# A head's values one unit step later behind the transposed probabilities

## The diff under test

A constant VALUES_LAG = 2 takes the place of the step between a unit's transposes and its head's values. The values, the copy of their result and its square come at step u + 2 instead of u + 1; the mean square of a differential head at u + 3 instead of u + 2, its root and its correction at u + 4 instead of u + 3. The number of steps of the loop stays 20. Nothing else is changed.

```diff
         GLU_AT = 2
+        VALUES_LAG = 2
...
# TensorE
-                for u in range(len(UNITS) + 2):
+                for u in range(len(UNITS) + VALUES_LAG):
                     if u < len(projections):
                         projections[u]()
                     if u + 3 < len(UNITS):
                         scores(l, u + 3)
-                    if 1 <= u <= len(UNITS) and heads_last(u - 1):
-                        values(l, u - 1)
-                    if u >= 2 and heads_last(u - 2) and UNITS[u - 2][0] == "d":
-                        head_norm(l, u - 2)
+                    if u >= VALUES_LAG and heads_last(u - VALUES_LAG):
+                        values(l, u - VALUES_LAG)
+                    if u > VALUES_LAG and heads_last(u - VALUES_LAG - 1) and UNITS[u - VALUES_LAG - 1][0] == "d":
+                        head_norm(l, u - VALUES_LAG - 1)
                     if u < len(UNITS):
                         turn_probs(l, u)
...
# ScalarE
-                for u in range(len(UNITS) + 2):
-                    if u >= 3 and heads_last(u - 3) and UNITS[u - 3][0] == "d":
-                        head_rstd(l, u - 3)
+                for u in range(len(UNITS) + VALUES_LAG):
+                    if u >= VALUES_LAG + 2 and heads_last(u - VALUES_LAG - 2) and UNITS[u - VALUES_LAG - 2][0] == "d":
+                        head_rstd(l, u - VALUES_LAG - 2)
                     if u + 2 < len(UNITS):
                         exps(l, u + 2)
                     if u < len(evacuations):
                         evacuations[u]()
-                    if 1 <= u <= len(UNITS) and heads_last(u - 1):
-                        head_out(l, u - 1)
+                    if u >= VALUES_LAG and heads_last(u - VALUES_LAG):
+                        head_out(l, u - VALUES_LAG)
                     if u < len(UNITS):
                         probs_evac(l, u)
...
# VectorE
-                    if u >= 3 and heads_last(u - 3) and UNITS[u - 3][0] == "d":
-                        head_norm(l, UNITS[u - 3][1])
+                    if u >= VALUES_LAG + 2 and heads_last(u - VALUES_LAG - 2) and UNITS[u - VALUES_LAG - 2][0] == "d":
+                        head_norm(l, UNITS[u - VALUES_LAG - 2][1])
```

## The program it belongs to

```python
# differential attention, 4 heads, values of width 128
s = einsum('bhqmd,bhkmd->bhmqk', q, k) * scale
p = softmax(where(mask, s, -inf))
a = p[:, :, 0] - lam * p[:, :, 1]
o = einsum('bhqk,bhkd->bhqd', a, v)
o = rmsnorm(o, subln_g) * (1.0 - lam_init)
# forgetting attention, 4 heads, values of width 64
s = einsum('bhqd,bhkd->bhqk', q, k) * scale
s = s + cum[..., :, None] - cum[:, :, None, :]
p = softmax(where(mask, s, -inf))
o = einsum('bhqk,bhkd->bhqd', p, v)
# then
mixed = concatenate([ssm_out, diff_out, fox_out], axis=-1)
res = res + mixed @ w_out[l]
```

## Baseline

| | |
|---|---|
| median of 3 runs | 1600.65 us |
| profiled execution, its time / its span | 1600.36 us / 1598.8 us |
| TensorE busy over the span | 1543.5 us (97%) |
| VectorE / ScalarE / GpSimd busy | 76% / 61% / 12% |
| attention, layer 0 | about 125 to 178 us |
| attention, layer 1 | about 518 to 577 us |

### Its profile

The page is one execution under the profiler, slowest core; times in us unless marked ns, Lnnn a source line. Parts: engine busy times, 40 slices in busy tenths (PEclk is TensorE's granted clock), DMA queues, the critical chain, the costliest instruction groups (busy, mean ns, idle before and its releaser), DMA issues.

```text
span 1598.8 us, 21750 instructions
## 1 busy us (share of the span) xinstructions
PE 1543.5 (97%) x7530; PEld 1245.4 (78%) x7530; DVE 1222.5 (76%) x1286; ACT 974.9 (61%) x1234; POOL 199.3 (12%) x244
## 2 busy tenths in 40 slices
PE   7999989999899988999999999999999999999997
PEld 5646779999765656888888888888888888888785
DVE  5877448554456633888988888888888888888897
ACT  1305334334211433888888888888888888888785
POOL 4455000210034302500000000000000000001100
PEclk9998899999999988999999999999999999999998
DMA  8401158953531106999999999999999999999993
GB/s 278 147 0 54 47 159 251 310 164 132 207 110 53 53 27 225 382 393 368 389 389 365 390 393 358 391 386 357 395 394 355 395 392 358 394 391 353 349 393 127
DMA packets 210602, 442.61 MB, mean 277 GB/s; under 512 B 13602, under 2 KB 40808, under 8 KB 210552
## 3 DMA queue, kind: packets, MB, share of 16 engines
q1 hardware_dynamic: 203832, 427.45, 74.2%
q0 software_dynamic: 3200, 11.56, 2.1%
q10 hardware_dynamic: 3520, 2.95, 0.7%
HBM read 426.17 MB, written 15.76 MB: 276 GB/s over the span
## 4 chain that ended last, share of the span: by engine, by line
PE 89%; DVE 6%; ACT 2%; DMA 1%; issue 1%; POOL 1%; DVEq 0%; ACTq 0%; POOLq 0%
PE bank L403 86%; PE bank L831 2%; DMA weight_ring<-in_moe_w 1%; PE bank L795 0%; DVE weights_lo L1850 0%; PE bank L575 0%; DMA late_region<-in_x 0%; PE bank L761 0%; DVE late_region L365 0%; DVE rstd L1499 0%; DVE rstd L1500 0%; DVE rstd L1497 0%; DVE hT L1509 0%; DVE cosT L366 0%; DVE attn_temps L1675 0%
## 5 line engine op out<-in xcount | busy, mean ns | idle before, releaser
L1850 DVE TENSOR_TENSOR weights_lo<-weight_ring,weights_hi 128x2048 fp32r<-128x2048 f32 x338 | 772.3, 2290 | 128.5 <-ACT weights_hi L1158 128.5
L1158 ACT ACTIVATE weights_hi<-weight_ring 128x1024 fp32r<-128x1024 f32 x676 | 712.5, 1061 | 163.8 <-PE bank L403 151.8
L403 PE MATMUL bank<-weights_hi,expert_hT_hi 128*128 128x512 f32 x896 | 354.5, 396 | 2.8 <-DVE expert_hT_lo L1913 2.1
L403 PE MATMUL bank<-weights_hi,expert_hT_lo 128*128 128x512 f32 x896 | 350.2, 391 | 0.0
L403 PE MATMUL bank<-weights_lo,expert_hT_hi 128*128 128x512 f32 x896 | 349.6, 390 | 0.0
L403 PEld LDWEIGHTS bank<-weights_hi,expert_hT_hi 128*128 128x128 f32 x896 | 168.6, 188 | 37.2 <-issue 2.3
L403 PEld LDWEIGHTS bank<-weights_hi,expert_hT_lo 128*128 128x128 f32 x896 | 168.5, 188 | 36.1
L403 PEld LDWEIGHTS bank<-weights_lo,expert_hT_hi 128*128 128x128 f32 x896 | 168.9, 188 | 33.9
L403 PE MATMUL bank<-weights_hi,expert_gT_hi 128*128 128x512 f32 x448 | 175.1, 391 | 0.0
L403 PE MATMUL bank<-weights_hi,expert_gT_lo 128*128 128x512 f32 x448 | 174.4, 389 | 0.0
L403 PE MATMUL bank<-weights_lo,expert_gT_hi 128*128 128x512 f32 x448 | 174.4, 389 | 0.0
(11 more groups left out here) (328 smaller groups left out, 1626.0 us busy)
## 6 DMA issues: line engine op xcount, KB each, us to landing
weight_ring<-in_moe_w SPq DMA_DIRECT2D x336, 1024.0 KB, 7.8
weight_ring<-in_dense_w SPq DMA_DIRECT2D x32, 1024.0 KB, 7.9
weight_ring<-in_w_in SPq DMA_DIRECT2D x8, 2048.0 KB, 13.3
weight_ring<-in_w_out SPq DMA_DIRECT2D x4, 2048.0 KB, 7.6
h_slots<-attn_temps SPq DMA_DIRECT2D x12, 514.0 KB, 10.5
attn_temps<-h_slots POOLq DMA_DIRECT2D x7, 514.0 KB, 7.4
y_slots<-hT POOLq DMA_DIRECT2D x7, 512.0 KB, 5.9
y_slots<-attn_temps SPq DMA_DIRECT2D x5, 512.0 KB, 12.4
```

What stands on the lines that cost most here:

```text
L403: return nc.tensor.matmul(o, lhsT, rhs, start=start, stop=stop)
L1158: return nc.scalar.activation(dst, src, ACT.Copy)
L1850: v.tensor_tensor(w_lo[:, m % SPLITS, :], mslot(m), w_hi[:, m % SPLITS, :].bitcast(F32), ALU.subtract).then_inc(ev("split_lo"), 1)
```

## Expected

No engine is full in the attention; a chain through VectorE, TensorE and ScalarE sets the pace. About half of 8.1 us of waits, 2 us per layer, was to return: 1600.7 - 4.2 gives 1596.5 us, range 1592.5 to 1600.8 us.

## Timing with the edit

About level: a run takes 0.17% more time than it did.

| | before | after |
|---|---|---|
| median of 20 runs | 1600.66 us | 1603.52 us |
| range | 1597.77 to 1603.60 us | 1601.80 to 1606.05 us |
| ratio, 95% interval | | 1.0017 (1.0010 to 1.0024) |
| profiled execution, its time / its span | 1600.36 / 1598.8 us | 1603.11 / 1601.6 us |
| TensorE busy | 1543.5 us | 1547.0 us |

A forecast was written before the change was run, and what follows sets the result against it.

The forecast's parts named there:

- the gain of 4.2 us: Both layers' attention: amount taken off 1600.7 us, from 2 us expected in layer 0 and 2 us in layer 1.
- The change takes one wait out of that chain: Attention's chain through all engines: TensorE's wait for ScalarE's transpose copies goes, 4.1 us in layer 0, 4.0 in layer 1.
- With one step more between them a copy is done when its values come up: Attention, both layers: ScalarE's copy of the transposes finishes before TensorE reaches that head's values; waits of 8.1 us concerned.
- about half as real: Attention: of 8.1 us of TensorE's waits for copies, 2 us return in layer 0 and 2 us in layer 1.
- The norms come a step later too: Rival, longer units' steps: ScalarE's work delays copies, 0.5 us per differential head, eight heads, 1604.7 us; slower by over 0.2%: 0.10.
- The limit by VectorE: Attention: VectorE busy 6.94 of 8 us (layer 0), 7.42 of 8 (layer 1), so part of TensorE's gain becomes waiting.

## Looking back

### Why the prediction was wrong

The forecast was 1596.5 us (1592.5 to 1600.8), faster; measured was 1603.52 us beside 1600.66, slower by 0.17%: the gain of 4.2 us did not come, and 2.9 us were lost.

**The main cause.** In layer 1 the first differential head's mean square fell behind TensorE's last input projection (a block of 3.83 us). Its norm (root on ScalarE, correction on VectorE) therefore left a time in which VectorE had nothing else to do (it is idle 4.93 us there now) and went between two units' scores, 551.47 to 553.69 us. With the change for this head in this layer alone the kernel took 1603.97 us beside 1601.41, all of the loss; with the whole change but for this head (in both layers) 1601.48 us beside 1601.15, none of it. In these runs the head's values, mean square, root and norm moved together; that it is the norm on VectorE that costs is read from the timelines, not tried alone. In layer 0 the old place of the norm was behind the projections already, and its attention changed by 0.4 us, less than two executions with the same code in that layer differ (0.8 us).

**How it becomes time.** The first step is in the timelines. Counted from the layer's first transposes, and with the norm now between the scores, VectorE's results for the last differential unit come 1.00 us later, that unit's transposes 1.06 us later, and TensorE waits 1.75 us for them. The second step is the clock, and it is only in part shown. Behind that wait TensorE's granted clock is at 0.50 from about 559 us, where it was whole until about 570 us; over 545 to 592 us it is 0.78 for 0.89, and the first block of the output projection takes 10.20 us for 9.19. The Trainium skill, page "TensorE: Matmul & The Clock Gate", Part 1, says that "the default state is throttled, and activity releases the throttle". The rows agree in that the half clock came behind the stretch in which TensorE was busy 3.25 of 5 us.

For the clock speak two things. The mean granted clock over all executions of a kernel is lower where its time is longer, which shows that the two go together and not which causes the other: 0.9785 before the change (1601.15 us), 0.9766 with it (1603.52 us), 0.9759 with this head alone in layer 1 (1603.97 us), 0.9727 with the four differential heads of both layers (1605.30 us), and 0.9784 with the forgetting heads alone (1601.54 us). And with ten unused matmuls that keep TensorE busier through this stretch in both kernels, the granted clock was 1.00 without the change and 0.96 with it, and the medians were 1597.35 and 1597.09 us: no loss shows.

Against it stands that the intervals of this pair leave up to 2.6 us for the change; that in the two traces, with the projection's first 16 matmuls at 7.13 us in both, the change still takes 1.69 us longer from the first transposes of layer 1 to the projection's second block (2.19 us without the unused matmuls); and that filling only the one gap of 1.75 us moved the low spell by five microseconds and left the time at 1604.16 us. So the moved head is shown to be the cause of the loss; how much of it is the delay on the path and how much the clock stays open.

**Point by point.**

- "The change takes one wait out of that chain": half right. The wait of the values for ScalarE's copies fell from 4.1 to 1.3 us in layer 0 and from 4.0 to 1.1 us in layer 1.
- "With one step more between them a copy is done when its values come up": this step failed. ScalarE does a unit's copy behind the exponential of the unit two ahead, and that waits for VectorE (2.49 us at 168.63). In layer 0 the transposes came 1.6 us earlier (166.28 for 167.88 us), but their copy started at 169.41 us, before at 169.21, and the last three values of layer 0 started at 169.83, 172.89 and 176.19 us, before at 169.62, 172.54 and 176.05.
- Of the waits of 8.1 us "about half as real", 2 us in each layer: the term measured nothing. With the forgetting heads alone one step later the kernel took 1601.54 us beside 1601.15, ratio 1.0000 (0.9991 to 1.0008), and with every head but the first differential one 1601.48 us, ratio 1.0002. (The sum also took off 4.2 us where its two halves make 4.) What TensorE no longer waited for ScalarE, it waited for VectorE's and GpSimd's probabilities (1.9 us once in layer 0, 1.8 us once in layer 1). The limit by VectorE was named and then priced at half; nothing was left of the gain that these runs can tell from zero.
- "The norms come a step later too" as the way to slower, 0.5 us for each of eight heads by ScalarE's order, 1604.7 us in all: the right part of the change, the wrong place. It is one head in one layer, and the timelines show VectorE, which lost the time beside a projection. That 1604.7 us lies near the measured 1603.52 us is luck. The projections at the head of the loop were not in the sum, although the same step moved the mean square across one.
- The clock was in no term. The stretches of before had it at 0.50 to 0.63 in parts of both attentions, and the sum treated it as given, when after the change such a spell began some ten microseconds earlier.

### What to carry to other kernels

When a step of a software pipeline moves, look first at its ends, where the loop holds other work: an operation off the path may have been free because it ran beside a long block, and one step later it isn't. A wait names the operation that released it; before counting on it to go, ask what that operation waited for itself, since a later consumer doesn't make an in-order engine reach it sooner. Where TensorE has many short waits, read the granted clock beside them, and compare variants also with TensorE kept busy, over several executions and not by one trace.

### What was not expected of the hardware

- Ten unused matmuls (128 by 256, fp32, some 0.6 us each in the trace), one at each of ten steps of layer 1's attention, made the kernel faster, 1597.35 us beside 1601.30, ratio 0.9977 (0.9967 to 0.9988). In the profiled executions the way from layer 1's first transposes to the second block of the output projection went from 586.69 - 517.94 = 68.75 us to 584.03 - 518.48 = 65.55 us, with the clock at 1.00 in place of 0.89.
- The clock does not follow the busy share of the moment: before the change TensorE was busy 3.92, 3.66 and 3.49 of 5 us from 555 to 570 us at full clock and only then fell, while after the change one stretch with 3.25 of 5 us was followed by 0.50, and with the ten unused matmuls one with 3.62 of 5 us by 0.66.
- Filling one gap of 1.75 us with four unused matmuls only postponed the lower clock, from about 559 to about 565 us.
